# Even layer of a hybrid decoder step: block selection on 64 rows, key rotation inside the weight stream, division at the end

## The diff under test

- The order of the tile groups becomes QB, KB, GA, IA, FA, QA, VB; SP loads by a loop per group.
- The keys' halves are swapped and roped inside the stream, after tiles 10 to 17; for that the first two rounds are written out on PE.
- ACT's Silu and Sigmoid over the groups IA and GA move into the sixth round.
- `S` is laid out as page, sample, head. The block gates are made with `S` as weights and one column of ones, so that each of 64 partitions holds the 8 gates of one sample and head. DVE ranks there with one comparison of all pairs, one for ties (masked by `before_`, set at the start), a sum and a threshold; the result, times the identity (`dropd`), is spread by PE over 128 partitions and added to `S`.
- The pieces of head 0's gates move one step earlier. PE starts head 0 after `oshift`, without the first two value pages, which join the next four.
- The exponentials are not divided any more. The sum over keys on PE, the reciprocal and one multiplication of the sample outputs come with and after the last head.
- POOL loads `reset` and `levm` once the last key page is used, then `blk`, then seven value pages, then stores k and v.

```diff
@@ -71,7 +71,8 @@
...
-Z_QB, Z_KB, Z_VB, Z_QA, Z_FA, Z_IA, Z_GA = (HEADS * n for n in range(7))
+Z_QB, Z_KB, Z_GA, Z_IA, Z_FA, Z_QA, Z_VB = (HEADS * n for n in range(7))
+GROUPS = (0, 1, 6, 5, 4, 3, 2)
...
@@ -184,7 +188,7 @@
...
-    S = se("S", [P, DEC, PAGES, HEADS])
+    S = se("S", [P, PAGES, DEC, HEADS])
...
@@ -458,6 +462,11 @@
...
+            continue
+        if p is E_IN:
+            for n, g in enumerate(GROUPS):
+                with sp.Fori(n * HEADS // 2 + (n == 0), (n + 1) * HEADS // 2) as i:
+                    load_pair(p, i, i * 2 + HEADS * (g - n))
...
@@ -584,7 +593,8 @@
...
-        value_pages(h, 0, 2)
+        if h:
+            value_pages(h, 0, 2)
...
@@ -605,7 +615,7 @@
...
-        value_pages(h, 2, 6)
+        value_pages(h, 2 if h else 0, 6)
...
@@ -632,6 +642,9 @@
...
+        if h == HEADS - 1:
+            pe.wait_ge(SV.sem, SV.at("tsum"))
+            mm(m[1][:, 0:64], ones[:, :], mxt[:, :, :], start=True, stop=True).then_inc(SP_.sem, SP_.one("den"))
...
@@ -754,33 +767,35 @@
...
-    with pe.Fori(0, 7) as b:
+    def sample_tiles(b, keys):
...
-                stream_tile(E_IN, b * 3 + (5 + c), j, whole=2 * c + j in WHOLE)
+                t = (b * 3 + (5 + c)) * 2 + j
+                swap = {0: lambda t=t: swap_halves(t - 2)} if keys and Z_KB <= t - 2 < Z_KB + HEADS else {}
+                stream_tile(E_IN, b * 3 + (5 + c), j, whole=2 * c + j in WHOLE, between=swap)
...
+    for b in range(2):
+        sample_tiles(b, True)
+    with pe.Fori(2, 7) as b:
+        sample_tiles(b, False)
...
-    pe.wait_ge(q_copied, DEC)
-    for h in range(HEADS):
-        swap_halves(Z_KB + h)
-    pe.wait_ge(RV.sem, RV.before(2 * HEADS))
-    pe.wait_ge(s_saved, DEC)
...
-    for k in range(2):
-        ins = mm(m[1][:, :], ones[:, :], Sv[:, :, :, k, :], start=(k == 0), stop=(k == 1))
+    pe.wait_ge(s_saved, DEC)
+    for g in range(PAGES):
+        ins = mm(m[1][0:64, g // 2:g // 2 + 1], S[:, g, :, :].rearrange("p b h -> p (b h)"), ones[:, 0:1], start=(g == 0), stop=(g == PAGES - 1), skip_group_check=True)
...
+    pe.wait_ge(q_copied, DEC)
+    pe.wait_ge(SV.sem, SV.at("dropd"))
+    mm(m[2][:, :], ones[0:64, :], dropd[:, :, :], start=True, stop=True).then_inc(SP_.sem, SP_.one("drop"))
...
-    pe.wait_ge(SV.sem, SV.at("tsum"))
...
-    pe.wait_ge(SV.sem, SV.before(1))
...
+    pe.wait_ge(SV.sem, SV.at("oshift"))
...
@@ -1097,6 +1112,11 @@
...
+                if (b, c, j) == (5, 1, 0):
+                    act.wait_ge(tile_free, Z_IA + HEADS)
+                    A(ze[:, Z_IA:Z_IA + HEADS, :], ze[:, Z_IA:Z_IA + HEADS, :], ACT.Silu).then_inc(gates_squashed, 1)
+                if (b, c, j) == (5, 2, 0):
+                    A(ze[:, Z_GA:Z_GA + HEADS, :], ze[:, Z_GA:Z_GA + HEADS, :], ACT.Sigmoid).then_inc(gates_squashed, 1)
...
@@ -1105,28 +1125,22 @@
...
-    act.wait_ge(tile_free, ZE)
-    A(ze[:, Z_IA:Z_IA + HEADS, :], ze[:, Z_IA:Z_IA + HEADS, :], ACT.Silu).then_inc(gates_squashed, 1)
-    A(ze[:, Z_GA:Z_GA + HEADS, :], ze[:, Z_GA:Z_GA + HEADS, :], ACT.Sigmoid).then_inc(gates_squashed, 1)
...
-    act.wait_ge(unit_used, 4 * ZE)
...
+    hgrn_gates(0, 0)
...
-    act.wait_ge(SP_.sem, SP_.at("gates"))
-    A(G[:, :, :, :].rearrange("p b j h -> p (b j h)"), m[1][:, :], ACT.Copy).then_inc(SA.sem, SA.one("G"))
-    hgrn_gates(0, 0)
...
+    hgrn_gates(0, 2)
...
-    hgrn_gates(0, 2)
-    act.wait_ge(SV.sem, SV.before(1))
+    act.wait_ge(SA.sem, SA.at("oexp"))
...
-    act.wait_ge(TV.sem, TV.at("sum"))
+    act.wait_ge(TV.sem, TV.at("share"))
...
@@ -1429,8 +1442,11 @@
...
+        else:
+            sample_shares()
...
+        dve.wait_ge(blk_landed, 16)
...
@@ -1452,65 +1468,55 @@
...
-        v.memset(cmp[:, :, :, :], 0.0).then_inc(SV.sem, SV.one("clear_cmp"))
-        v.memset(rank[:, :, :, :], 0.0).then_inc(SV.sem, SV.one("rank0"))
-        dve.wait_ge(SA.sem, SA.at("G"))
...
-        for i in range(BLOCKS):
...
-                v.tensor_tensor(cmp[:, :, 0:i, :], G[:, :, i:i + 1, :].to_broadcast([P, DEC, i, HEADS]), G[:, :, 0:i, :],
...
-        v.tensor_scalar(cmp[:, :, :, :], rank[:, :, :, :], float(TOPK), -1.0, ALU.is_lt, ALU.add).then_inc(SV.sem, SV.one("keep"))
...
-        v.tensor_scalar(cmp[:, :, :, :], cmp[:, :, :, :], BIG, None, ALU.mult).then_inc(SV.sem, SV.one("minus"))
...
-        hgrn_gates(0, 0)
+        v.tensor_copy(G[:, :], m[1][0:64, 0:BLOCKS]).then_inc(SV.sem, SV.one("G"))
...
+        other, this = G[:, None, :].to_broadcast([64, BLOCKS, BLOCKS]), G[:, :, None].to_broadcast([64, BLOCKS, BLOCKS])
+        v.tensor_tensor(over[:, :, :], other, this, ALU.is_gt).then_inc(SV.sem, SV.one("over"))
+        v.tensor_tensor(tie[:, :, :], other, this, ALU.is_equal).then_inc(SV.sem, SV.one("tie"))
+        dve.wait_ge(earlier_set, BLOCKS)
...
+        v.tensor_tensor(tie[:, :, :], tie[:, :, :], before_[:, :, :], ALU.mult).then_inc(SV.sem, SV.one("first"))
...
+        v.tensor_tensor(over[:, :, :], over[:, :, :], tie[:, :, :], ALU.add).then_inc(SV.sem, SV.one("worse"))
...
+        v.tensor_reduce(rank[:, :], over[:, :, :], AX_X, ALU.add).then_inc(SV.sem, SV.one("rank"))
...
+        v.tensor_scalar(drop[:, :], rank[:, :], float(TOPK), -BIG, ALU.is_ge, ALU.mult).then_inc(SV.sem, SV.one("drop"))
...
+        v.tensor_tensor(dropd[:, :, :], ident[0:64, None, 0:64].to_broadcast([64, BLOCKS, 64]),
+                        drop[:, :, None].to_broadcast([64, BLOCKS, 64]), ALU.mult).then_inc(SV.sem, SV.one("dropd"))
+        dve.wait_ge(hc_landed, 32)
+        hgrn_gates(0, 1)
+        dve.wait_ge(SP_.sem, SP_.at("drop"))
...
-        hgrn_gates(0, 1)
...
+        hgrn_gates(0, 2)
...
-        hgrn_gates(0, 2)
+        hgrn_gates(0, 3)
...
+    def sample_shares():
...
-        v.tensor_tensor(S[:, :, :, :], S[:, :, :, :], own[:, :, None, :].to_broadcast([P, DEC, PAGES, HEADS]), ALU.mult)\
...
@@ -1587,6 +1593,10 @@
...
+    v.memset(before_[:, :, :], 0.0).then_inc(earlier_set, 1)
+    dve.wait_ge(earlier_set, 1)
+    for n in range(1, BLOCKS):
+        v.memset(before_[:, n, 0:n], 1.0).then_inc(earlier_set, 1)
...
@@ -1614,6 +1624,9 @@
...
+            t = 6 * b + HEADS + n
+            if Z_KB <= t - 2 < Z_KB + HEADS:
+                rope(t - 2)
...
@@ -1626,19 +1639,14 @@
...
-    for h in range(HEADS):
-        rope(Z_KB + h)
...
+    dve.wait_ge(tile_free, ZE)
...
-    v.tensor_copy(vs[:, :, :], ze[:, Z_VB:Z_VB + HEADS, SEQ:TOK]).then_inc(SV.sem, SV.one("vs"))
...
-    dve.wait_ge(hc_landed, 48)
-    dve.wait_ge(gates_squashed, 2)
+    dve.wait_ge(lo_done, 4 * ZE)
+    hgrn_gates(0, 0)
...
-    hgrn_gates(0, 3)
...
@@ -1647,11 +1655,13 @@
...
+    v.tensor_tensor(oS2[:, :, :], oS2[:, :, :], own[:, :, :].rearrange("p b h -> p h b"), ALU.mult).then_inc(TV.sem, TV.one("share"))
...
@@ -1749,19 +1759,20 @@
...
-    pool.wait_ge(tile_free, ZE)
-    pool.wait_ge(RV.sem, RV.before(2 * HEADS))
-    pool.dma_start(kT_out, ze[:, Z_KB:Z_KB + HEADS, :]).then_inc(kv_stored, 16)
-    pool.dma_start(vT_out, ze[:, Z_VB:Z_VB + HEADS, :]).then_inc(kv_stored, 16)
-    pool.wait_ge(unit_used, 4 * ZE)
-    pool.wait_ge(lo_done, 4 * ZE)
...
-    pool.dma_start(blk[:, :], c_blk).then_inc(hc_landed, 16)
...
+    pool.wait_ge(tile_free, ZE)
+    pool.wait_ge(RV.sem, RV.before(2 * HEADS))
+    pool.wait_ge(unit_used, 4 * ZE)
+    pool.wait_ge(lo_done, 4 * ZE)
+    pool.dma_start(blk[:, :], c_blk).then_inc(blk_landed, 16)
...
+        if n == VSLOTS:
+            pool.dma_start(kT_out, ze[:, Z_KB:Z_KB + HEADS, :]).then_inc(kv_stored, 16)
+            pool.dma_start(vT_out, ze[:, Z_VB:Z_VB + HEADS, :]).then_inc(kv_stored, 16)
...
```

More of the change, by code:

```diff
@@ L162, in hybrid_step @@
         with ExitStack() as part:
-            G = sb("G", [P, DEC, BLOCKS, HEADS], F32, part)
-            cmp = sb("cmp", [P, DEC, BLOCKS, HEADS], F32, part)
-            rank = sb("rank", [P, DEC, BLOCKS, HEADS], F32, part)
+            G = sb("G", [64, BLOCKS], F32, part)
+            over = sb("over", [64, BLOCKS, BLOCKS], F32, part)
+            tie = sb("tie", [64, BLOCKS, BLOCKS], F32, part)
+            rank = sb("rank", [64, BLOCKS], F32, part)
+            drop = sb("drop", [64, BLOCKS], F32, part)
+            dropd = sb("dropd", [64, BLOCKS, 64], F32, part)
         sb("ring_space", [P, 2 * SLOTS, UNIT])
@@ L205, in hybrid_step @@
             oS2 = se("oS2", [P, HEADS, DEC])
-            vs = se("vs", [P, HEADS, DEC])
+            before_ = se("before_", [64, BLOCKS, BLOCKS])
             Pb = se("Pb", [P, PAGES * HEADS])
@@ L359, in hybrid_step @@
         h_s0_landed, hp_stored, hs_stored = sem("h_s0_landed"), sem("hp_stored"), sem("hs_stored")
-        SVn = (["qk", "vs", "clear_cmp", "rank0"] + [f"{w}{i}" for i in range(BLOCKS) for w in (("gt", "ge", "add") if 0 < i < BLOCKS - 1 else (("ge", "add") if i == 0 else ("gt", "add")))]
-               + ["keep", "minus", "bias", "tmax", "rmax", "diag", "mxa", "shift", "oshift", "tsum", "den", "rden", "p", "po"])
-        SV = Steps(sem("sel_vector"), SVn)
```

(27 more changed lines are left out.)

53 lines of the change are left out of this document (19 added, 34 removed).

## The computation

```python
kmean = mean of k_past over blocks of 256        # 8 blocks of 2 pages of 128 keys
gate = einsum('bthd,bjhd->bthj', q, kmean)       # 8 samples x 8 heads x 8 blocks
_, idx = lax.top_k(gate, 3)                      # 3 blocks per sample and head
p = softmax(concatenate([s_sel, s_own]))         # scaled scores of those blocks, and of the own key
o = p_sel @ v_sel + p_own * v_own
```

## Where the time went without the edit

| what | value |
|---|---|
| median of 3 runs | 3005.08 us (3002.82 to 3005.39) |
| the profiled execution, its own time | 3000.7 us |
| its span, first to last instruction | 2999.1 us |
| mean granted TensorE clock | 0.970 |
| busy share PE, DVE, ACT, POOL | 94%, 69%, 50%, 5% |
| bytes read and written | 597.50 MB and 28.73 MB |

### Profiler output for the unedited kernel

How to read it: one execution, slowest core, us unless ns; L and a number is a source line. 1 busy time by engine, 2 the same in 40 slices (tenths; PEclk the granted TensorE clock), 3 DMA queues, 4 the chain that set the end, 5 groups by cost and what they waited for, 6 DMA issues and landing times.

```text
span 2999.1 us, 68533 instructions
## 1 busy us (share of the span) xinstructions
PE 2816.2 (94%) x22499; PEld 2652.2 (88%) x22499; DVE 2070.8 (69%) x5790; ACT 1488.2 (50%) x2935; POOL 144.6 (5%) x277
## 2 busy tenths in 40 slices
PE   7999965888999999999999989999899999999997
PEld 6888853547999999999999888887899999999997
DVE  5899988786677776567566656676566777657656
ACT  4454432324577555455454445454467755445444
POOL 0122211321000000000000000000000000000000
PEclk9999987889999999999999999999899999999999
DMA  6799975987455555555555655555455555555554
GB/s 213 269 351 349 355 248 200 332 315 266 167 193 177 187 182 179 181 180 187 177 172 203 210 204 205 203 203 185 155 167 185 180 181 180 181 182 181 188 167 135
DMA packets 181586, 627.93 MB, mean 209 GB/s; under 512 B 19537, under 2 KB 40417, under 8 KB 177105
## 3 DMA queue, kind: packets, MB, share of 16 engines
q1 hardware_dynamic: 135056, 449.74, 43.6%
q0 software_dynamic: 37920, 138.97, 12.8%
q10 hardware_dynamic: 8480, 37.59, 3.5%
HBM read 597.50 MB, written 28.73 MB: 209 GB/s over the span
## 4 chain that ended last, share of the span: by engine, by line
PE 73%; DVE 16%; DMA 4%; issue 3%; ACT 3%; ACTq 0%; DVEq 0%; POOL 0%; POOLq 0%; SPq 0%
PE stream L495 23%; PE stream L496 22%; PE stream L497 22%; DVE kring L1321 5%; DVE wlo L1195 3%; DMA kring<-in_cache_k 2%; PE stream L570 1%; DMA vring<-in_cache_v 1%; PE mix L619 1%; PE mix L717 1%; PE mix L724 1%; PE mix L684 0%; DVE rows L1437 0%; DVE r L1535 0%; DVE QE L1386 0%
## 5 line engine op out<-in xcount | busy, mean ns | idle before, releaser
L852 ACT ACTIVATE whi<-raw 128x512 fp32r<-128x512 f32 (+1 forms) x1640 | 983.7, 619 | 903.7 <-PE stream L497 805.3
L1195 DVE TENSOR_TENSOR wlo<-raw,whi 128x512 fp32r<-128x512 f32 (+1 forms) x1640 | 1062.9, 679 | 514.7 <-ACT whi L852 502.8
L495 PE MATMUL stream<-hB_hi,whi 128*128 128x264 f32 x2816 | 800.2, 284 | 2.5 <-DVE ab L1262 2.5
L496 PE MATMUL stream<-hB_lo,whi 128*128 128x264 f32 x2816 | 798.5, 284 | 0.0
L497 PE MATMUL stream<-hB_hi,wlo 128*128 128x264 f32 x2816 | 798.0, 283 | 0.0
L495 PE MATMUL stream<-hA_hi,whi 128*128 128x264 f32 x2464 | 718.2, 291 | 46.2 <-DVE wlo L1195 22.8
L496 PE MATMUL stream<-hA_lo,whi 128*128 128x264 f32 x2464 | 705.4, 286 | 9.7 <-issue 9.7
L497 PE MATMUL stream<-hA_hi,wlo 128*128 128x264 f32 x2464 | 704.3, 286 | 0.0
L495 PEld LDWEIGHTS stream<-hA_hi,whi 128*128 128x128 f32 x2464 | 470.7, 191 | 72.4 <-DVE wlo L1195 33.8
L495 PEld LDWEIGHTS stream<-hB_hi,whi 128*128 128x128 f32 x2816 | 531.0, 189 | 3.0 <-DVE wlo L1195 2.9
L496 PEld LDWEIGHTS stream<-hB_lo,whi 128*128 128x128 f32 x2816 | 531.4, 189 | 0.1
(11 more groups left out here) (305 smaller groups left out, 2746.6 us busy)
## 6 DMA issues: line engine op xcount, KB each, us to landing
raw<-in_w_f_in SPq DMA_DIRECT2D x352, 512.0 KB, 3.2
kring<-in_cache_k POOLq DMA_DIRECT2D x128, 512.0 KB, 6.3
raw<-in_w_f_o SPq DMA_DIRECT2D x128, 512.0 KB, 3.2
raw<-in_w_odd_in SPq DMA_DIRECT2D x128, 512.0 KB, 4.0
raw<-in_w_even_in SPq DMA_DIRECT2D x112, 512.0 KB, 6.2
vring<-in_cache_v POOLq DMA_DIRECT2D x92, 512.0 KB, 6.1
raw<-in_w_f_o SPq DMA_DIRECT2D x64, 384.0 KB, 3.5
v_spare<-in_cache_v POOLq DMA_DIRECT2D x36, 512.0 KB, 6.3
```

The source lines that it names most:

```text
L495: mm(bank, hi, p.src[0][:, kt, :], start=first, stop=False)
L496: mm(bank, hi, p.src[1][:, kt, :], start=False, stop=False)
L852: A(whi[:, 4 * j + k, 0:n], raw[:, 4 * j + k, 0:n], ACT.Copy).then_inc(hi_done, 1)
L1195: v.tensor_tensor(wlo[:, 4 * j + k, 0:n], raw[:, 4 * j + k, 0:n], whi[:, 4 * j + k, 0:n].bitcast(F32), ALU.subtract).then_inc(lo_done, 1)
```

## Measured

Faster: a run takes 0.82% less time than it did.

The kernel after the change takes 2981.65 us (median of 4 runs, 2977.41 to 2982.89), the kernel before 3004.76 beside it (4 runs). The ratio is 0.9918, 95% interval 0.9904 to 0.9932: 24.6 us less, between 20 and 29 (the two medians lie 23.1 apart). The profiled execution after the change has a span of 2981.3 us, that of before 2999.1, so the two traces differ by 17.8 us, less than the medians do: the profiled execution of before (3000.7) lies under all four of its runs, that of after (2982.89) is the longest of its four.

The account below looks back on a forecast made before the run. PE, DVE and DMA nearly fill the first stream rounds; from last score copy to head 0 (the seam), DVE's line bounds. Seam 35.1 less, stream 7.7 more, tail 0.3 more: 27.1 less, forecast 2978 us, range 2970 to 2990.

Parts of the forecast that it names:

- qk to gates: After the last score copy: product qk 0.2, PE's sum with hand-over 0.75, 32 gate instructions 3.0 us.
- Selection: DVE's block ranking before head 0: small operations take 2.4 us in place of 13.4.
- Spread: PE spreads dropd before head 0 by two 512-column instructions: 1.2 us, within 1.0 to 1.9.
- The rest: From bias and maximum to the start of head 0, steps keep their lengths: 12.5 us together.
- Tables: Before head 0, the scan no longer waits for reset and levm: nothing, other end 2.4 us.
- Squashes: ScalarE's Silu and Sigmoid in the sixth projection round cost nothing; at worst a few us of wait on DVE.
- Value pages: In head 0, value pages requested later cost nothing; other end 6.6 us.
- The stream: Projection rounds up to the last score copy: eight key ropes add 7.7 us, 9.1 if nothing absorbs them.
- (a): Rival: the projection rounds absorb the key ropes, costing 0 to 2 us instead of 7.7; 2971 us, chance 0.16.
- (b): Rival: head 0's value pages come 6.6 us late and DVE waits; gain 20.5, 2984.5 us, chance 0.15.
- (c): Rival, before head 0: levm 2.4 late, gates 8 not 3, dropd 1.9; gain 8.1 less, 2986 us, chance 0.10.
- (d): Rival: instruction fetch stalls at SP's new loops and PE's straight-line tiles add 43 us; 3021 us, chance 0.03.

Follow-up runs that it names:

- e6: The kernel after the change, with POOL's two stores issued ahead of the tables again and the value pages behind both; 2983.93 us.
- c1_after: The kernel after the change, no edit, timed again beside the variants; 2979.17 us, ratio 0.9908 to the kernel before.
- e5: The kernel after the change, with ScalarE's Silu and Sigmoid put back behind the projection stream; 2981.36 us.
- e1: The kernel after the change, with the keys' eight swaps and ropes put back behind the projection stream; 2981.82 us.
- e2: The kernel after the change, with the keys' rotation (swaps and ropes) left out altogether; 2973.41 us.
- e3: The kernel after the change, with only the 64 sample columns roped in the stream, prompt columns before and inside the heads; 2962.0 us, ratio 0.9846.
- e8: The kernel after the change, with the odd layer's three-turn loop written out on PE, ScalarE and VectorE; 2961.96 us.

## Afterwards

### Why the prediction held, step by step

Forecast 2978, measured 2981.65. The mechanism is the predicted one, with these sizes. Zero is, as in the prediction, the end of the last score copy (439.03 in the trace after).

**qk to gates**: 0.2+0.75+3.0 forecast, 4.14 in the first trace after (443.17 less 439.03) and 2.74 where PE kept its full clock (e6: 438.27 less 435.53). The 32 instructions are 0.063 us each at 2.4 GHz, below the 0.08 that the prediction had as its lowest, and 0.107 in the trace where the clock fell; the 3.0 was no value of either case but lay between them. By the Trainium skill (TensorE: Matmul & The Clock Gate, section LDWEIGHTS), where a weight load's time goes by its columns alone, the estimate was 1.7. At full clock 2.03 was measured, so at that level the rule is nearer than mine, and the trace with the falling clock (3.42) is nearer to mine.

**Selection**: 2.4 forecast, 2.3 measured. **Spread**: 1.2 forecast, 2.2 from the end of dropd to bias; the two instructions took 2.04 at the 1.2 GHz level, at a granted clock of 0.50 in c1_after as in after. My reason for 1.2, that PE will have stood less long, was wrong: it stood 2.46 us ahead of them, and the clock was down in both. **The rest**: 12.5 forecast, 12.17. **Tables**: no wait, and e6 shows the cover's price, 3.3 to 4.7 us. **Squashes**: nothing in the stream that shows, and 4.4 to 5.9 back in the seam if they stand behind it (e5). **Value pages**: head 0 took 29.7 us (29.9 before). Together the seam lost 34.4 us, with 35.1 forecast; with the gates at the full clock it lost 35.8 (c1_after).

**The stream**: forecast +7.7, 8.4 by the means over twelve traces, some 4 either way. A piece of its reasoning stays open: I let the second round's idle 1.44 us absorb a part. By the means of the same traces the first save copy comes 5.1 us later and the second 8.7 (about 4 and 8 forecast), so the second round grew by some 3.5 of its 4.56, as if a part were absorbed; but between the first two traces it grew by 4.5, and the waits for key pages that would do the absorbing lie anywhere from 0 to 2.6 us in that round. What I took for the end of the stream, one trace, carries a scatter of 7 us; of the +13 between the two traces, over the 11 that I had named as the limit, 8.4 are the ropes' by these means and the rest is of the size of that scatter.

**The rivals**: (a) fell with e1, the second round of e2 and the means of the stream's ends. (b): qdec waits for nothing, and the wait ahead of head 0's mask product is 4.98 us where it was 5.12. It stood there before the change too, so as a sign of (b) it was ill chosen; what speaks against (b) is that it did not grow. (c): only PE's part, 1.2 us of its 8.1 (gates 0.2, spread 1.0). The range ends at 2990, although by the prediction's own terms (b) and (c) together, 14.7 us, would give 2992.7. (d): the straight-line tiles and SP's loops cost nothing that shows: in the first two rounds of the trace after PE has no idle time by "issue", and through the eight rounds DVE waits 0.6 us in all for anything but key pages. But the place (d) points to exists. The kernel had loop turns that cost 6 to 8 us each, some 1300 us behind the change, and the change could have moved them either way, by up to 14 us; it happened to leave them (69.3 and 69.6 before, 69.0 and 69.9 after). Neither a rival nor the range of the prediction allowed for that, so that the whole run came out within 4 us of the forecast was luck in this part.

Open stays why a round's key pages land up to 4 us later in one execution than in another, what e3 would give with the swap issued earlier, which was not tried, and what the engines wait for at the loop's turn. The fastest kernels measured are e8 and e3, 2962 us both, 17 to 20 us under the kernel after.

### What to carry to other kernels

Before a wait is priced, ask what is late next behind it: the 10.61 us for levm were worth 6.8. Work moved onto the engine that bounds a stage costs there about what it cost where it came from (8.4 and 10.5 us here), and that engine's idle time in one trace is scatter as much as slack. And compare stages, not only whole runs: an edit shifts the code of every loop behind it, and here that alone was worth 11 us, more than most of the parts under test.
